# Program ends of a two-block kernel: order and size of the first loads and of the output, place of the angle and conditioning work

### Which function is being tuned?

```python
def hybrid_layer(x, pos, g_pre, w_in, ...):              # first block, two layers
    h = rmsnorm(x, g_pre) @ w_in
    ...                                                  # windowed, latent (with rope) and stick-breaking attention, gated convolution
    return x + rmsnorm(y @ w_out, g_post)

# second block, two layers; c and c_ctx are the conditioning vectors
mod_x = silu(c) @ w_mod[i] + b_mod[i]
mod_c = silu(c_ctx) @ w_mod[i] + b_mod[i]
sh1, sc1, ga1, sh2, sc2, ga2 = split(mod_x, 6)
hx = rmsnorm_2(x, g_pre_mix[i]) * (1.0 + sc1) + sh1
...
x = x + ga1 * rmsnorm_2(mix_x, g_post_mix[i])
fx = rmsnorm_2(x, g_pre_ffn[i]) * (1.0 + sc2) + sh2
x = x + ga2 * rmsnorm_2(conv_ffn(fx, ...), g_post_ffn[i])
```

### Which lines change?

SyncE loads constants and positions first, then x in four parts of 512 KB with a semaphore for each half; the conditioning vector and the modulation bias come after the first weights and parameters. ScalarE's sigmoid is moved behind the conversion of the normalised x, its two sines behind the fourth product, and the sigmoid's product on VectorE behind the first low parts of x. The first block's two layers become straight code on SyncE, ScalarE and VectorE (a Python loop in place of the register loop); TensorE and GpSimd keep their register loop. At the end x is written in four transfers of 512 KB, each when its two tiles are updated.

```diff
         @block.sync
         def _(sp):
+            sp.dma_start(cst[:], consts).then_inc(consts_loaded, 16)
             sp.dma_start(pos_t[64:96, :], pos).then_inc(consts_loaded, 16)
-            sp.dma_start(cst[:], consts).then_inc(consts_loaded, 16)
-            sp.dma_start(modp_t[:], modp).then_inc(consts_loaded, 16)
-            sp.dma_start(cbc, cond).then_inc(consts_loaded, 16)
-            sp.dma_start(x_t[:].rearrange("p (c t) -> p c t", c=KD), x_in.rearrange("c p t -> p c t")).then_inc(x_loaded, 16)
-            with sp.Fori(0, DEPTH) as l:
+            for i in range(4):
+                sp.dma_start(x_t[:, 1024 * i:1024 * (i + 1)].rearrange("p (c t) -> p c t", c=2),
+                             x_in[2 * i:2 * i + 2].rearrange("c p t -> p c t")).then_inc(x_loaded[i // 2], 16)
+            for l in range(DEPTH):
...
                 sp.dma_start(mw[:], mla_w[l]).then_inc(sm["params"], 16)
+                if l == 0:
+                    sp.dma_start(cbc, cond).then_inc(cond_loaded, 16)
+                    sp.dma_start(modp_t[:], modp).then_inc(cond_loaded, 16)
...
-            sp.wait_ge(*after_ctx("x2_updated_a", 8 * (1 + DEPTH)))
-            sp.wait_ge(*after_ctx("x2_updated_b", 8 * (1 + DEPTH)))
-            sp.dma_start(out.rearrange("c p t -> p c t"), x_t[:].rearrange("p (c t) -> p c t", c=KD)).then_inc(out_written, 16)
-            sp.wait_ge(out_written, 16)
+            for i in range(4):
+                sp.wait_ge(*after_ctx("x2_updated_a", 8 * (1 + DEPTH) - 3 + i))
+                sp.wait_ge(*after_ctx("x2_updated_b", 8 * (1 + DEPTH) - 3 + i))
+                sp.dma_start(out[2 * i:2 * i + 2].rearrange("c p t -> p c t"),
+                             x_t[:, 1024 * i:1024 * (i + 1)].rearrange("p (c t) -> p c t", c=2)).then_inc(out_written, 16)
+            sp.wait_ge(out_written, 64)
...
         @block.scalar
         def _(act):
-            act.wait_ge(consts_loaded, 64)
-
-            for i, dst in ((0, SIN), (1, COS)):
-                act.wait_ge(sin_in, i + 1)
-                nc.scalar.activation(dst, dst, ACT.Sin).then_inc(rope_ready, 1)
-
-            nc.scalar.activation(csig, cbc, ACT.Sigmoid).then_inc(small_set, 1)
-            act.wait_ge(x_loaded, 16)
-            with act.Fori(0, DEPTH) as l:
+            act.wait_ge(small_set, 1)
+            for l in range(DEPTH):
...
-                w_high(0)
-                w_high(1)
+                if l:
+                    w_high(0)
+                    w_high(1)
                 for c in range(KD):
 
+                    act.wait_ge(x_loaded[c // 4], 32)
                     act.wait_ge(*at("x_updated_b" if c % 2 else "x_updated_a", c // 2 + 1 - 4))
                     nc.scalar.activation(H[c], X[c], ACT.Square).then_inc(sm["x_squared"], 1)
+                if not l:
+                    w_high(0)
+                    w_high(1)
                 rstd(0, "x_summed", 1, D, RSTD[0])
                 for c in range(KD):
                     act.wait_ge(*at("xs_ready", c + 1))
                     nc.scalar.activation(XH[c], H[c], ACT.Copy).then_inc(sm["xh_ready"], 1)
 
+                def condition():
+
+                    act.wait_ge(cond_loaded, 32)
+                    nc.scalar.activation(csig, cbc, ACT.Sigmoid).then_inc(small_set, 1)
+
+                def rope_sin():
+
+                    for i, dst in ((0, SIN), (1, COS)):
+                        act.wait_ge(sin_in, i + 1)
+                        nc.scalar.activation(dst, dst, ACT.Sin).then_inc(rope_ready, 1)
+                    nc.scalar.preload_act_table_set(LNEXP)
+
+                if l == 0:
+                    condition()
...
-                after = {4: [lambda: lat_square(0)], 5: [lambda: lat_square(1)], 6: [lambda: lat_square(2)],
+                after = {3: [rope_sin] if l == 0 else [],
+                         4: [lambda: lat_square(0)], 5: [lambda: lat_square(1)], 6: [lambda: lat_square(2)],
...
-            dve.wait_ge(small_set, 2)
-            link(nc.vector.tensor_tensor(cbc, csig, cbc, ALU.mult))
-            dve.wait_ge(rope_ready, 2)
-            dve.wait_ge(x_loaded, 16)
-            with dve.Fori(0, DEPTH) as l:
+            link_cond = link
+            for l in range(DEPTH):
...
                 x_low("xh_ready", "xl_b", H)
+                if l == 0:
+                    dve.wait_ge(small_set, 2)
+                    link_cond(nc.vector.tensor_tensor(cbc, csig, cbc, ALU.mult))
...
                 def rotate(i, dst):
+                    dve.wait_ge(rope_ready, 2)
```

More of the change, by code:

```diff
@@ L185, in build @@
         ctx_loaded = ctx.enter_context(nc.semaphore("ctx_loaded"))
-        x_loaded = ctx.enter_context(nc.semaphore("x_loaded"))
+        x_loaded = [ctx.enter_context(nc.semaphore(f"x_loaded{i}")) for i in range(2)]
         consts_loaded = ctx.enter_context(nc.semaphore("consts_loaded"))
+        cond_loaded = ctx.enter_context(nc.semaphore("cond_loaded"))
         waits_passed = ctx.enter_context(nc.semaphore("waits_passed"))
@@ L455, in _ @@
                 pe.sem_inc(sm[name], START[name])
-            pe.wait_ge(consts_loaded, 64)
+            pe.wait_ge(consts_loaded, 32)
             with pe.Fori(0, DEPTH) as l:
@@ L1400, in _ @@
             nc.vector.memset(eps_t[:, 1:2], 1.0).then_inc(small_set, 1)
-            dve.wait_ge(consts_loaded, 64)
+            dve.wait_ge(consts_loaded, 32)
             link = Link(dve, link_rope, 0)
@@ L1625, in _ @@
                 dve.wait_ge(*at("mod_used", 4 * MODN))
+                dve.wait_ge(cond_loaded, 32)
                 link(nc.vector.tensor_tensor(mtmp[:, 0:96], mtmp[:, 0:96], mtmp[:, 96:192], ALU.add))
```

### What did one profiled run look like?

One profiled execution on the slowest core, in us unless ns is written; L12 is line 12 of the kernel. 1 busy time (PEld: TensorE's weight loads), 2 busy tenths in 40 slices (PEclk: granted clock), 3 DMA queues, 4 the chain that ended last, 5 costly groups with the idle time before them and its releaser, 6 DMA issues.

```text
span 2709.8 us, 37944 instructions
## 1 busy us (share of the span) xinstructions
PE 2424.4 (89%) x11870; PEld 1859.5 (69%) x11870; DVE 1670.2 (62%) x3180; ACT 1033.9 (38%) x1728; POOL 712.8 (26%) x542
## 2 busy tenths in 40 slices
PE   5999876999877888997998889999979989899996
PEld 3767544866646767887675668888857567688885
DVE  6868668868769667754547546563153583656512
ACT  3333453233453435544324334443233251444421
POOL 2201134211124334354110142223421003222233
PEclk9989988999988899998999999999999999999998
DMA  4523213432224323454221013323232101132321
GB/s 153 194 86 109 71 49 128 169 117 104 71 78 143 101 71 125 154 159 151 86 86 48 1 63 93 101 93 101 94 115 84 70 1 47 63 100 93 101 94 62
DMA packets 71529, 259.44 MB, mean 96 GB/s; under 512 B 7873, under 2 KB 9314, under 8 KB 69444
## 3 DMA queue, kind: packets, MB, share of 16 engines
q1 hardware_dynamic: 71364, 257.42, 28.4%
HBM read 255.29 MB, written 2.10 MB: 95 GB/s over the span
## 4 chain that ended last, share of the span: by engine, by line
PE 69%; DVE 13%; issue 9%; ACT 6%; POOL 1%; DMA 1%; DVEq 0%; ACTq 0%; SPq 0%; POOLq 0%
PE banks L969 6%; PE banks L971 6%; PE banks L965 6%; PE banks L994 4%; PE banks L988 4%; PE banks L987 4%; PE banks L703 3%; PE banks L704 3%; PE banks L708 3%; PE banks L480 2%; PE banks L863 2%; PE banks L481 2%; PE banks L485 2%; PE banks L882 2%; PE banks L893 2%
## 5 line engine op out<-in xcount | busy, mean ns | idle before, releaser
L1983 POOL TENSOR_TENSOR wl_t<-ring,wh_t 128x512 fp32r<-128x512 f32 x132 | 222.0, 1684 | 508.6 <-ACT wh_t L1240 508.6
L1441 DVE CUSTOM_DVE_ANT_0 banks<-m_t 128x512 f32<-128x512 f32 x384 | 314.2, 818 | 11.4 <-issue 0.7
L2025 POOL TENSOR_TENSOR wl_t<-ring,wh_t 128x512 fp32r<-128x512 f32 x132 | 170.9, 1295 | 488.2 <-ACT wh_t L1350 488.1
L1664 DVE TENSOR_TENSOR wl_t<-ring,wh_t 128x512 fp32r<-128x512 f32 x132 | 102.8, 781 | 226.6 <-ACT wh_t L1240 222.6
L1926 POOL TENSOR_TENSOR wl_t<-ring,wh_t 128x512 fp32r<-128x512 f32 x72 | 110.8, 1541 | 442.3 <-ACT wh_t L1058 442.2
L480 PE MATMUL banks<-xh_t,wh_t 128*128 128x512 f32 x512 | 209.1, 408 | 7.3 <-DVE y_t L1612 5.2
L969 PE MATMUL banks<-xh_t,wl_t 128*128 128x512 f32 (+1 forms) x960 | 204.2, 355 | 6.8 <-DVE wl_t L1868 6.8
L965 PE MATMUL banks<-xh_t,wh_t 128*128 128x512 f32 (+1 forms) x960 | 204.7, 355 | 5.7 <-DVEq L1865 5.6
L481 PE MATMUL banks<-xl_t,wh_t 128*128 128x512 f32 x512 | 202.9, 396 | 0.0
L971 PE MATMUL banks<-xl_t,wh_t 128*128 128x512 f32 (+1 forms) x960 | 202.9, 354 | 0.0
L1240 ACT ACTIVATE wh_t<-ring 128x1024 fp32r<-128x1024 f32 x132 | 138.9, 1054 | 162.7 <-PE banks L994 162.4
(11 more groups left out here) (344 smaller groups left out, 4940.6 us busy)
## 6 DMA issues: line engine op xcount, KB each, us to landing
ring<-w_d SPq DMA_DIRECT2D x338, 512.0 KB, 3.5
m_t<-wmod_d SPq DMA_DIRECT2D x96, 512.0 KB, 3.5
qh_t<-tables_d SPq DMA_DIRECT2D x6, 1024.0 KB, 4.7
m_t<-tables_d SPq DMA_DIRECT2D x6, 1024.0 KB, 6.9
par<-p_d SPq DMA_DIRECT2D x4, 696.0 KB, 4.7
x_t<-x_in_d SPq DMA_DIRECT2D x1, 2048.0 KB, 11.4
big<-tables_d SPq DMA_DIRECT2D x2, 1024.0 KB
out_d<-x_t SPq DMA_DIRECT2D x1, 2048.0 KB, 7.1
```

Source lines behind the costliest of these rows:

```text
L1441: nc.vector.tensor_tensor_reduce(out=mod_scratch, in0=MRING[i % RM][:, half * 512:(half + 1) * 512], in1=cbc[:, w * D + half * 512:w * D + ...
L1983: pool.tensor_tensor(WL[j % 2][:, 0:512], slot2(j)[:, 0:512], WH[j % 2][:, 0:512].bitcast(F32), ALU.subtract).then_inc(sm2["w2_lo_a"], 1)
L2025: pool.tensor_tensor(WL[q % 2][:, 0:512], slot2(24 + q)[:, 0:512], WH[q % 2][:, 0:512].bitcast(F32), ALU.subtract).then_inc(sm2["w2_lo_a"], 1)
```

### How long did it take before?

| | |
|---|---|
| median of 3 runs | 2721.55 us (2718.03 to 2723.92) |
| the profiled execution's own time | 2711.67 us |
| its span in the trace | 2709.8 us |
| TensorE busy | 2424.4 us (89%) |
| VectorE busy | 1670.2 us (62%) |
| ScalarE busy | 1033.9 us (38%) |
| GpSimd busy | 712.8 us (26%) |
| mean granted TensorE clock | 0.959 |

### What happened to the run time?

New time over old: 0.9917, so faster.

| | before | after |
|---|---|---|
| median | 2718.03 us (2714.83 to 2723.92, 5 runs) | 2698.34 us (2693.49 to 2700.24, 5 runs) |
| ratio, 95% interval | | 0.9917 [0.9896, 0.9938] |
| span in the profile | 2709.8 us | 2696.6 us |
| TensorE busy | 2424.4 us (89%) | 2430.7 us (90%) |
| VectorE busy | 1670.2 us (62%) | 1672.9 us (62%) |

The medians differ by 19.7 us. The ratio is not the quotient of the two medians (that is 0.9928): 0.9917 stands for 22.6 us of 2718.03, its interval for 16.9 to 28.3 us. The two profiled executions differ by only 13.2 us, because the profiled execution of the kernel before (2711.67 us) was quicker than all five of its timed runs above. So the two traces are compared stretch by stretch and not by their spans.

What follows compares the result with a forecast made beforehand. At the start only a serial chain, from conditioning load through angles, sines, sigmoid and table loads to squares, sums and scaling of x, was taken as the bound; 16.5 - 1.5 + 4 + 2 + 3.5 = 24.5 us gave 2697 us, range 2686 to 2708.

Steps and rivals of the forecast that it cites:

- The start: First layer's start: with the serial chain ahead of the squares gone, scaling of x begins near 20 us, 16.5 us earlier.
- 1.1 MB less in front: Loads at the start: with 1.1 MB less ahead of x, its first half lands at about 9 us, the rest at 11.5.
- Given back: First layer: the moved conditioning product and later sigmoid delay VectorE's take of the second product and TensorE's fourth, about 1.5 us.
- The jump back at the second layer: First block's layer boundary: straight code removes VectorE's jump back, where it stood 4.81 us; counted as 4 us gained.
- Fewer register instructions: First block's straight code: fewer register instructions may give some 2 us more.
- The output: Kernel's end: only a quarter of the output follows the last update, about 3.5 us instead of 7.1; 3.5 us saved.
- The other side: First block: longer code makes VectorE and ScalarE wait for instructions, some 30 us, ending about 2727 us; slower by over 0.2%: 0.03.

### Why was the prediction right, and where a step of it was off?

Forecast were 2697 us with 2686 to 2708; measured 2698.34 us against 2718.03 before, a ratio of 0.9917 [0.9896, 0.9938]. That the two lie 1.3 us apart is partly luck: the forecast gain of 24.5 us was taken off 2721.55 us, the median of the first three runs of the kernel before; off the 2718.03 us of all five it would have given 2693.5. The main cause is the one named: at the start a serial chain of loads, rope angles, sines, sigmoid and table loads stood ahead of the squares of x. Without it the first scaling of x begins at 19.88 in place of 36.52 us, and in a second pair of profiles at 21.58 in place of 37.93.

- **The start, forecast 16.5 us: 16.64, and 16.35 in the second pair.** With the calculations moved but the loads in the old order the scaling began at 25.91 us, so the move gives about 10.6 us and the loads 6. The changed kernel's start varies: in three profiles with that start the scaling began at 18.80, 19.88 and 21.58 us. The first half of x was forecast at 9 us and the rest at 11.5; they were there at 8.98 and 11.80, and over the three profiles at 7.8 to 9.6 and 10.5 to 12.3, so the close hit is luck in part. The reason given, 1.1 MB less in front, is the smaller part of it and not shown by itself: with that alone, and x in one transfer, x landed at 12.9 us and the scaling began at 24.67, only 1.2 us ahead of the old loads, less than that spread. The four parts and the two semaphores bring the other 4.8 us (3.1 to 5.9 against the three profiles), since squares and sums begin on the first half. The Trainium skill, "Perfetto Trace Analysis", section "DMA Optimizations", says that splitting DMAs into smaller chunks may allow some of them to start sooner. The first half of x at 8.98 us, against 12.9 for all of x in one transfer, agrees.
- **Given back, forecast 1.5 us: 0.65, and 0.42 in the second pair.** The place was right, the size too large: the conditioning's product, moved behind the normalisation, holds up VectorE's take of the second product, and TensorE's fourth product waits for that, but 1.31 us in place of 0.67 before. The sines behind the fourth product cost nothing that the trace shows.
- **The jump back at the second layer, forecast 4 us: 3.2 to 3.5, but not seen at the layer's end.** VectorE stood idle in the kernel before for 4.81 and 5.12 us there in two profiles, in every kernel with straight code not at all. From the end of the first layer to the second one's scaling it takes 8.6 and 8.9 us with the loop and 5.1 to 5.6 with straight code; the load of mw, issued at the boundary, now ends the wait. The Trainium skill, "Runtime: NRT & Kernel Launch", section "Instruction fetch mechanics", says that a taken branch to code that isn't at hand has to fetch it before the engine goes on. The idle time with no releaser agrees with that, though no row here shows the fetch itself. From one layer's end to the next one's it took 425.0 and 429.4 us with the loop, and 424.9 to 426.1 in five profiles of straight code and 433.0 in a sixth. So the boundary's gain doesn't stand out from that spread. The spread is mostly TensorE's: from its scaling to its end the second layer had TensorE busy for 367.0 us at a granted clock of 0.94 in one profile of the kernel before, and for 377.1 us at 0.92 in one of the changed kernel, while the rest of that stretch took 49.4 and 49.7 us with the loop and 49.8 to 50.8 with straight code. Up to 1.4 us of the gain may be lost again there.
- **Fewer register instructions, forecast 2 us: not shown.** This step missed. There are some 1,500 instructions fewer in the profile, and "issue" falls from 9 to 5% of the chain, but the first layer from its scaling to its end took 419.9 and 421.5 us with the loop and 417.9 to 421.1 without, and without TensorE's busy time 49.7 and 48.5 with the loop and 47.4 to 50.3 without. With the straight code alone the kernel took 2714.36 us, a ratio of 0.9975 [0.9961, 0.999]; the kernel before measured against itself came out at 1.0016 [1.0001, 1.003]. Whether the straight code brings more than about 3 us is open.
- **The output, forecast 3.5 us: 4.35.** A quarter of the output lands in 2.8 us, less than the 3.5 of a ring load of that size by which it was costed; the last update of x starts 4.91 us before the end in place of 9.26, and 9.2 with one transfer put back.
- **The other side**, VectorE and ScalarE waiting for instructions again and again in the longer code, didn't come: from 20 to 880 us both profiles of the changed kernel list one such wait of VectorE, of 0.3 us, and none of ScalarE, and the straight code alone didn't make the kernel slower.

The terms as the traces show them give 16.6 - 0.65 + 3.3 + 4.35 = 23.6 us, the forecast was 24.5. The two timed comparisons give 19.7 and 18.2 us by their medians (2718.03 to 2698.34 us, 2718.83 to 2700.61) and 22.6 and 18.5 us by their ratios (0.9917 and 0.9932). The 1 to 5 us between are no more than TensorE's busy time varies. In the two pairs of profiles the time in which TensorE was not busy fell by 19.5 us (285.4 to 265.9) and by 25.4 us (287.6 to 262.2). Its busy time, for the same 11870 matmuls, was 6.3 and 5.0 us longer after the change (2424.4 to 2430.7, 2434.0 to 2439.0), but two profiles of one kernel differ in it by 9.6 and 8.3 us. Whether the change itself lengthens it stays open.

### What carries over to other kernels?

Look at what the first useful instruction of a kernel waits for, and move ahead of it only what it reads: small preparations that nobody needs soon (the sines are first read at 146 us in the changed kernel) belong in an engine's later idle time. Cut the first load and the last store into parts with a wait for each, so that the work begins on the first part and only the last part follows the last update; putting the load first without cutting it brought 1.2 us here, which is within the spread of single profiles, and cutting it 3.1 to 5.9. Where a step gains 3 us in a kernel of 2700, show it in the trace at the place itself, and in more than one profile, since the times of two runs of one kernel differ by more.

### What did the runs show of the hardware?

- Two halves of x issued ahead of the weights landed at 9.0 and 11.8 us, and in two more profiles of the same start at 7.8 and 10.5 and at 9.6 and 12.3; the same 2 MB as one transfer, in the same place, landed at 12.9. With the one transfer 3.4 MB had moved until 12.5 us, where x and what came ahead are 2.6 MB: the weights queued behind x didn't wait until it was through.
- A quarter of the output (512 KB) took 2.8 us from issue to landing, the whole of it 7.1 us.
- VectorE stood idle for 4.81 and 5.12 us, with nothing shown that it waited for, where its layer loop jumped back; with the two layers as straight code it didn't.
- One kernel's runs on one chip went from 2711.85 to 2728.92 us with no edit, and its comparison with itself gave 1.0016 [1.0001, 1.003]. One and the same layer took 420.0 and 427.6 us in two profiles of the changed kernel, with TensorE busy for 369.7 us at a granted clock of 0.94 and for 377.1 us at 0.92.
